# Tile 1's mLSTM query, key and value projections placed among tile 0's groups and reading the same weight chunks, with another order of the first tile's groups

### What does this kernel compute?

```python
h = rms_norm(x, norm_g)
mq, mk, mv, mo, mz, mi, mf, aq, ak, av, az, gm, ga = split(h @ w_in + b_in)   # 5 x 512, 2 x 4, 4 x 512, 2 x 1024
q, k = split(silu(causal_conv4(concat(mq, mk))))             # mLSTM, 4 heads of 128, chunks of 64
h_m  = sigmoid(mo) * rms_norm(mlstm(q, k, mv, mi, mf))
h_a  = band_attention(rms_norm(aq), rms_norm(ak), av)        # 8 heads of 64, own chunk + 8 before
u_m  = (h_m * silu(mz)) @ w_bm
u_a  = (h_a * silu(az)) @ w_ba
y    = x + (sigmoid(gm) * u_m + sigmoid(ga) * u_a) @ w_out
```

### Which lines change?

Tile 1's `mq`, `mk` and `mv` groups go between tile 0's of the same pieces, and take the chunks that tile 0 loaded (`SHARED`). Tile 0's groups get a new order written out one by one; tile 1's `mo` and `mz` are made later. Tile 1's input loads and norms are placed earlier. The position table `SHIFT` gets other values. The relative-bias constants are staged in the memory of the attention keys and no longer in that of the gates, and the waits move with them.

```diff
+SHARED = ((1, "mq"), (1, "mk"), (1, "mv"))
 ...
-    pair("mq", 0, "mo", 0)
-    pair("mk", 0, "mz", 0)
-    for i in range(NP):
+    for name, t, i in (
+        ("mq", 0, 0), ("mo", 0, 0), ("mq", 0, 1), ("mo", 0, 1), ("mq", 1, 0), ("mq", 0, 2), ("mo", 0, 2), ("mq", 1, 1),
+        ("mq", 0, 3), ("mo", 0, 3), ("mq", 1, 2), ("mz", 0, 0), ("mq", 1, 3), ("mz", 0, 1), ("mk", 0, 0), ("mz", 0, 2),
+        ("mk", 1, 0), ("mk", 0, 1), ("mz", 0, 3), ("mk", 1, 1), ("mk", 0, 2), ("mv", 0, 0), ("mk", 1, 2), ("mk", 0, 3),
+        ("mv", 0, 1), ("mk", 1, 3), ("mv", 0, 2), ("mv", 0, 3), ("aq", 0, 0), ("mv", 1, 0), ("aq", 0, 1), ("mv", 1, 1),
+        ("aq", 0, 2), ("mv", 1, 2), ("aq", 0, 3), ("mv", 1, 3), ("az", 0, 0), ("az", 0, 1), ("az", 0, 2), ("az", 0, 3),
+        ("ak", 0, 0), ("av", 0, 0), ("ak", 0, 1), ("av", 0, 1), ("ak", 0, 2), ("av", 0, 2), ("ak", 0, 3), ("av", 0, 3),
+        ("ga0", 0, 0), ("gm0", 0, 0), ("ga0", 0, 1), ("gm0", 0, 1), ("ga0", 0, 2), ("gm0", 0, 2), ("ga0", 0, 3), ("gm0", 0, 3)):
+        g(name, t, i)
+    for i in range(1, NP):
         p = i - 1
-        pair("aq", i, "mv", i)
+        if i > 1:
+            pair("aq", i, "mv", i)
+        else:
+            pair("aq", i, "mo", i)
         pair("ak", i, "av", i)
-        if i == 0:
-            pair("az", 0, "mq", 1)
-            pair("ga0", 0, "mk", 1)
-            pair("gm0", 0, None, 0)
-            continue
-        if i + 1 < NP:
+        if i == 1:
+            pair("wb0", p, "az", i)
+            pair("gm1", p, "ga1", p)
+            pair("wb1", p, "mz", i)
+            pair("wout0", p, "mq", i + 1)
+            pair("wout1", p, "mk", i + 1)
+            pair("ga0", i, "gm0", i)
+        elif i + 1 < NP:
 ...
+    chunks_from = max(at[("tm", 0, "mv", 1)] + 1.2, at[("fm", 0, "mk", 3)] + 5)
 ...
-            light += spread(x, at[("fm", i - 2, "ga1", 3)] - 6 if i > 1 else at[("fm", 0, "mk", 3)], at[("fm", i, "mq", 0)] - 1)
+            light += spread(x, at[("fm", i - 2, "ga1", 3)] - 6 if i > 1 else -1.0, at[("fm", i, "mq", 0)] - 1)
 ...
-            if (s[1], name, c) not in load_of:
+            if (s[1], name) in SHARED:
+                load_of[(s[1], name, c)] = load_of[(0, name, c)]
+            elif (s[1], name, c) not in load_of:
 ...
-        relt = thg[:].bitcast(F32)
+        relt = KTr[:].bitcast(F32)
```

More of the change, by code:

```diff
@@ L254 @@
 SHIFT = {
[14 rows of a table removed]
+    ("ac", "S"): -0.4,
+    ("ac", "S", 0, 2): 0.6,
+    ("ac", "S", 0, 3): -0.2,
+    ("ac", "S", 1): 1.0,
+    ("ac", "S", 1, 2): 1.6,
+    ("an", "S", 0, 0): -0.1,
+    ("aps", "S", 1, 0): -0.6,
+    ("at", 0): 1.1,
+    ("at", 0, 3): 0.4,
+    ("el", 0): -0.1,
+    ("ft", "S"): -0.4,
+    ("ft", "S", "ak", 3): -1.45,
+    ("ft", "m", "mq"): -0.65,
+    ("ft", 0): 0.1,
+    ("ft", 0, "ak", 3): 1,
+    ("ft", 0, "mk"): -0.8,
+    ("ft", 0, "mq"): -0.8,
+    ("ft", 1): -0.1,
+    ("ft", 1, "aq", 2): -0.6,
@@ new lines @@
+    ("ft", 1, "mk"): -0.8,
+    ("ft", 1, "mk", 1): 0.2,
+    ("ft", 1, "mq"): -0.2,
+    ("fu", "S"): -0.2,
+    ("fu", "m", "mk"): 0.4,
+    ("fu", "m", "mq"): -0.6,
+    ("fu", 0): -0.4,
+    ("fu", 0, "mk"): -1.6,
+    ("fu", 0, "mk", 2): 0.4,
+    ("fu", 0, "mq"): -1.4,
+    ("fu", 0, "mq", 3): 2.5,
+    ("fu", 1, "aq", 3): 1,
+    ("fu", 1, "mk"): -1.4,
+    ("fu", 1, "mq"): -1.4,
+    ("fu", 7): 0.2,
+    ("fu", 7, "mq"): -0.25,
+    ("fv", "S"): -0.2,
+    ("fv", "S", "ak", 1): 0.4,
+    ("fv", "S", "aq"): -0.6,
@@ new lines @@
+    ("fv", "S", "aq", 1): -0.6,
+    ("fv", "S", "az"): 3.5,
+    ("fv", "m", "aq"): 2.45,
+    ("fv", 0): -0.1,
+    ("fv", 0, "ak"): -0.1,
+    ("fv", 1, "ak", 3): 2.5,
+    ("fv", 1, "mz"): 0.6,
+    ("fv", 7, "aq"): 1.65,
+    ("gc", "S"): 1.6,
+    ("gc", "m", 0): 7.95,
+    ("gc", 0): -0.1,
+    ("ko", "S"): 2.5,
+    ("ma", 0): -0.4,
+    ("ma", 1, 3): -1.6,
+    ("mb", "S"): -0.6,
+    ("mb", "S", 0): -1.6,
+    ("mb", 1): -0.6,
+    ("mb", 1, 1): -0.2,
+    ("mc", "S"): 1,
+    ("mc", "m", 2): 1.25,
@@ new lines @@
+    ("mc", 0): 0.2,
+    ("mc", 0, 0): 0.3,
+    ("mc", 1, 3): 0.1,
+    ("md", "S"): -0.4,
+    ("md", "S", 0): 1,
+    ("md", 0): -0.1,
+    ("md", 0, 2): 0.4,
+    ("md", 1, 0): 0.4,
+    ("mf", "S"): 0.4,
+    ("mf", 0, 2): -0.4,
+    ("mg", "S", 1): -0.1,
+    ("mg", 0, 1): 0.6,
+    ("mg", 0, 3): 0.4,
+    ("mh", 0): -0.1,
+    ("mh", 1, 2): -0.6,
+    ("mh", 7, 2): -1.05,
+    ("sc", "S", 0): -0.2,
+    ("sc", "S", 0, 2): 0.4,
+    ("sc", "S", 1): 1.4,
+    ("sc", "m"): 0.4,
+    ("sc", "m", 0, 1): 0.2,
@@ L269 @@
+    ("sc", 0, 0, 0): 0.6,
+    ("sc", 1): -0.6,
+    ("sc", 7, 0, 1): 0.2,
+    ("tv", 0, "av"): 0.2,
+    ("tv", 0, "mv"): -0.2,
+    ("tv", 0, "mv", 1): 1.6,
+    ("tv", 1, "av"): -0.2,
+    ("tv", 1, "av", 1): -0.4,
+    ("tv", 1, "mv", 1): -0.6,
     ("xb", "m", 3): -0.8,
+    ("xl", "S", 0): -2.5,
+    ("xl", 0): 1.6,
+    ("xl", 0, 3): -0.1,
 }
@@ L312, in plan @@
         end = at[("gb", i, 0, 0)]
-        light += stretched(a_marks(T), at[("tm", i, "av", 3)] + (3.2 if i else 6), at[("fm", i + 1, "aq", 0)] + 0.9 if i + 1 < NP else end - 1.8)
-        light += stretched(m_marks(T), at[("fm", i, "mz", 3)] - (6 if i == NP - 1 else 7.5) if i else at[("tm", 0, "mv", 1)] + 14, end - 1.6)
+        light += stretched(a_marks(T), at[("tm", i, "av", 3)] + (3.2 if i else 3.5), at[("fm", i + 1, "aq", 0)] + 0.9 if i + 1 < NP else end - 1.8)
+        light += stretched(m_marks(T), at[("fm", i, "mz", 3)] - (6 if i == NP - 1 else 7.5) if i else chunks_from + 9.5, end - 1.6 if i else at[("fm", 1, "aq", 0)])
         if T.last:
@@ L332, in plan @@
     light += [(18, ("al", SM, 0, 0)), (21.1, ("al", SM, 0, 1))]
-    light += spread(a_units_s(S), at[("tm", 0, "av", 3)] + 2.3, at[("fm", 0, "gm0", 3)])
+    light += spread(a_units_s(S), at[("tm", 0, "av", 3)] + 2.3, at[("fm", 1, "ak", 0)])
     light += [(at[("tm", 0, "av", 3)] + 3.5, ("ko", SM, 0))]
-    light += stretched(m_marks(S), at[("tm", 0, "mv", 1)] + 1.2, at[("tm", 0, "mv", 1)] + 13)
+    light += stretched(m_marks(S), chunks_from, chunks_from + 9)
     light = [(p + shift(s), n, s) for n, (p, s) in enumerate(light)]
@@ L1104, in scalar_program @@
                         toff, hf = c4 + (4 if name[1] == "a" else 0), int(name[2])
-                        if t == 0:
-                            W.wait_ge(*at("d_eb", 1))
                         if gates_of(t, hf) == "last":
@@ L1397, in vector_program @@
                                 W.wait_ge(*at("p_s", (SM, 1, 1)))
+                        else:
+                            W.wait_ge(*at("d_eb", 1))
                         kd = KTn[:, c4, 0:NT] if sm else KTv[:, T.slot, c4, 0:NT]
@@ L1492, in vector_program @@
                     j, tk = s[2], s[3]
-                    W.wait_ge(*at("p_sk", key))
+                    W.wait_ge(*at("p_sk", key)); W.wait_ge(*at("d_eb", 1))
                     if j:
```

### What did one profiled run look like?

How to read it: one execution, slowest core, us unless ns; L and a number is a source line. 1 busy time by engine, 2 the same in 40 slices (tenths; PEclk the granted TensorE clock), 3 DMA queues, 4 the chain that set the end, 5 groups by cost and what they waited for, 6 DMA issues and landing times.

```text
span 1273.6 us, 29075 instructions; the slowest of 8 cores (1261.5 to 1273.6 us)
## 1 busy us (share of the span) xinstructions
PE 1189.7 (93%) x8537; PEld 601.3 (47%) x8690; DVE 859.0 (67%) x1678; ACT 758.9 (60%) x1560; POOL 332.5 (26%) x556
## 2 busy tenths in 40 slices
PE   4838889989989999999999999999999999999998
PEld 2413455445445454445545444445545454545453
DVE  3576777836778468874698568864798467875435
ACT  3646767555665666665776555655775666657440
POOL 6114231334311232122221232122221241221313
PEclk9979989999999999999999999999999999999999
DMA  8999773697884657677484757656484656677473
GB/s 181 211 225 196 170 126 93 134 236 185 209 220 126 172 154 187 162 215 199 133 216 135 200 160 192 173 146 191 129 235 129 173 158 174 161 215 205 123 224 126
DMA packets 125671, 222.90 MB, mean 175 GB/s; under 512 B 22272, under 2 KB 24080, under 8 KB 125264
## 3 DMA queue, kind: packets, MB, share of 16 engines
q1 hardware_dynamic: 104304, 197.17, 54.6%
q0 software_dynamic: 20464, 22.59, 12.7%
q10 hardware_dynamic: 752, 1.27, 0.4%
HBM read 201.24 MB, written 40.17 MB: 190 GB/s over the span
## 4 chain that ended last, share of the span: by engine, by line
PE 76%; DVE 6%; issue 6%; DMA 5%; ACT 4%; POOL 1%; SPq 0%; DVEq 0%; ACTq 0%; POOLq 0%; another core or an unknown queue 0%
PE ps_B L783 40%; PE ps_B L793 9%; PE ps_B L959 8%; PE ps_B L971 6%; PE ps_B L884 3%; PE ps_B L900 2%; DVE sb_CA L1319 2%; PE ps_B L774 1%; DMA sb_ybuf<-x_p 1%; DMA sb_ring<-w_all 1%; PE ps_B L804 1%; PE ps_B L767 1%; DMA sb_xin<-x_p 1%; DMA wscr<-sb_ring 1%; DMA sb_scr<-x_p 1%
## 5 line engine op out<-in xcount | busy, mean ns | idle before, releaser
L783 PE MATMUL ps_B<-sb_hT,sb_ring 128*128 128x512 bf16 x2719 | 646.2, 382 | 20.2 <-DVE sb_hT L1234 5.3
L783 PEld LDWEIGHTS ps_B<-sb_hT,sb_ring 128*128 128x128 bf16 x2816 | 261.7, 98 | 305.8 <-issue 23.6
L1172 ACT ACTIVATE sb_PT<-ps_B 128x512 bf16<-128x512 f32 x280 | 151.9, 600 | 54.1 <-PE ps_B L884 54.1
L1319 DVE SCALAR_TENSOR_TENSOR sb_CA<-sb_zr,sb_cpack,sb_CA 128x512 f32<-128x512 bf16 x192 | 149.8, 780 | 21.9 <-POOL sb_zr L1587 6.6
L793 PE MATMUL ps_B<-sb_ring,sb_hT 128*128 128x512 bf16 x498 | 122.5, 386 | 14.3 <-DVE sb_mixT L1338 7.3
L1675 POOL TENSOR_TENSOR sb_mixT<-sb_scr 128x512 bf16<-128x512 f32 x60 | 81.5, 1359 | 207.9 <-DVE sb_scr L1532 187.2
L1112 ACT ACTIVATE sb_thg<-ps_B,sb_bfm_h 128x512 bf16<-128x512 f32 x120 | 83.0, 693 | 68.1 <-PE ps_B L783 64.5
L971 PE MATMUL ps_B<-sb_ring,sb_mixT 128*128 128x512 bf16 x495 | 118.3, 379 | 2.9 <-DVE sb_C_f L1467 1.1
L1532 DVE SCALAR_TENSOR_TENSOR sb_scr<-sb_thg,ps_B 128x512 f32<-128x512 bf16 x116 | 77.1, 683 | 52.0 <-PE ps_B L959 45.8
L1063 ACT ACTIVATE sb_zr<-ps_B,sb_cpack 128x512 bf16<-128x512 f32 x64 | 44.3, 692 | 86.8 <-PE ps_B L783 70.9
L1639 POOL TENSOR_TENSOR sb_rho<-sb_wcol,sb_mhalf 128x4 f32<-128x4 f32 (+1 forms) x34 | 41.0, 1207 | 207.9 <-DVE sb_wcol L1451 205.0
(11 more groups left out here) (258 smaller groups left out, 1818.0 us busy)
## 6 DMA issues: line engine op xcount, KB each, us to landing
sb_ring<-wscr SPq DMA_DIRECT2D x476, 256.0 KB, 4.0
sb_ring<-w_all POOLq DMA_DIRECT2D x68, 256.0 KB, 9.7
wscr<-sb_ring SPq DMA_DIRECT2D x68, 256.0 KB, 8.6
sb_xin<-x_p SPq DMA_DIRECT2D x30, 512.0 KB, 5.1
sb_ybuf<-x_p SPq DMA_DIRECT2D x56, 256.0 KB, 5.0
y_p<-sb_ybuf SPq DMA_DIRECT2D x56, 256.0 KB, 3.7
v_p<-sb_stage SPq DMA_DIRECT2D x8, 256.0 KB, 2.4
k_p<-sb_KTr POOLq DMA_DIRECT2D x2, 1024.0 KB, 7.0
```

Of the source, the lines that this page charges most:

```text
L783: i = pe.matmul(bank(s)[:, 0:NT], lhsT=wv[:, kc, :], rhs=hTv[p][:, kc, 0:NT], start=(kc == 0), stop=(kc == 7))
L1172: act.activation(out=PT[:, o:o + 512], in_=bank(s, n)[:, :], func=AF.Exp, scale=0.125) \
L1319: dve.scalar_tensor_tensor(out=acc, in0=zr[z][:, jt:jt + 512], scalar=cw[:, ch * 4 + jt:ch * 4 + jt + 1], in1=acc, op0=ALU.mult, op1=ALU.a ...
```

### How fast was the old version?

| | before |
|---|---|
| median of 3 executions | 1274.76 us (1274.43 to 1276.71) |
| the profiled execution: own time / span of its slowest core | 1275.12 / 1273.6 us |
| spans of the eight cores | 1261.5 to 1273.6 us |
| TensorE matmul busy | 1189.7 us (93%) |
| VectorE, ScalarE, GpSimd busy | 859.0, 758.9, 332.5 us (67%, 60%, 26%) |
| TensorE clock granted, mean of the cores | 0.985 to 0.989 |
| one tap of the convolution on VectorE (L1319), mean | 780 ns, 192 of them |

### Faster or slower?

The edit cost 1.8% of the run time.

The change makes the kernel slower. Its median is 1298.4 us (1296.2 to 1298.9) against 1274.8 us; the ratio is 1.0181, with a 95% interval of 1.0160 to 1.0202. The forecast was 1260 us, faster. The profiled execution took 1298.4 us, with a span of 1296.9 us on its slowest core; every core is longer than before (1287.8 to 1296.9 us). Some executions of every kernel here, the kernel before included, fall into a second, slower state (one of the four of this kernel, at 1476.6 us, with which the median is 1298.6 us), and they are left out everywhere.

A forecast was written before the change was run, and what follows sets the result against it. The prediction took TensorE as the bound over the whole span, but not while tile 0 begins. About half of 25.4 us idle plus 6 us of clock was won: 1274.8 - 15 = 1260 us, range 1249 to 1273 us.

The forecast's parts named there:

- 25.4 us are idle: From 60 to 120 us, as tile 0 begins, TensorE's matmuls are busy for only 9.35, 10.75 and 14.46 us of 20.
- twelve groups of tile 1: Moved into 60 to 120 us and the stretch ahead, about 1.9 us each, 23 us of work needing no new chunk.
- about half of 25.4 + 6 = 31 us as won, 15 us: From 60 to 120 us, half of 25.4 us idle plus 6 us of low clock was to be won.
- the four input blocks: Tile 1's input loads of 512 KB each, brought forward by the change; no separate time was given for them.
- 6 us of such a price: From 60 to 120 us, granted clocks of 0.93, 0.60 and 0.91 cost about 0.7, 4.3 and 1.3 us more.
- The rival that the prediction named: VectorE and tile 1's input loads delay tile 0, so pauses only move: near 1279 us; chance of slower 0.11.
- Its VectorE half: In the rival, VectorE, already busy 15 of 20 us in the critical stretch, delays tile 0's own norms and convolutions.
- The 25 us of convolution: Convolution work on VectorE that the change brings forward, about 25 us, into a stretch where VectorE is already busy.

### Why was the prediction wrong?

**What was right.** The prediction said that TensorE is not the bound from 60 to 120 us, that 25.4 us are idle there and that twelve groups of tile 1, needing no new chunk, would fill about half. The idle time in that stretch did fall by 12.8 us, to 12.7, but that is not all the twelve groups' doing: TensorE came into the stretch with 14.3 us less work done, and caught up there. The cleaner figure is from a run with tile 1's norms left out, the first loads in their old order, tile 2's first loads sooner and the transposes of tile 0's gates later: there TensorE was idle for 15.5 us, 9.9 us less than before. Fewer new weights were needed too: 27 first loads were issued in the first 120 us, 35 before, and no group waits for one.

**The step that failed.** "So I count about half of 25.4 + 6 = 31 us as won, 15 us" counts only the stretch that gains. To multiply with tile 1's activations so early, TensorE needs them normed and transposed, and the change puts these four transposes between tile 0's first groups, where nothing had waited before. The prediction named the four input blocks as bytes (512 KB each) that are brought forward, and in its rival as loads that delay tile 0; its sum gave the stretch ahead of 60 us no cost. It lost 14.3 us there: TensorE waited 12.0 us for these blocks, and its first transposition came 4.9 us late. The chain of norms is the main cause of the loss: with tile 1's loads, sums and scaling left out and its transposes reading tile 0's blocks, the kernel took 1286.3 us, 0.95% over the kernel before instead of 1.81%, and the idle time of the first 60 us fell from 34.7 to 22.1 us. That run takes the work away together with the waits, so its 11 us are the worth of the whole chain.

**Not the bytes.** With tile 1's loads cut to a thirty-second of their size, the waits for its blocks were 12.1 us against 12.0. The trace of the kernel after shows where they come from: the first block's ready sum of squares stood from 23.2 to 31.75 us behind weight and constant issues and fills on GpSimd, and because tile 1 has two input buffers, the third block's load could be issued only at 33.6 us, when the first had been scaled. No run moved the root or added a buffer, so the share of each link is not shown.

**A second cause, which the prediction did not see, is at 300 us.** The new order has tile 2's query groups follow eight positions sooner after tile 0's last gates, so that its input loads were issued at 290.0 us and later, and ScalarE waited for the first from 293.2 us to its landing at 302.2. TensorE stood for 9.1 us, to 305.9 us. With these two loads issued ten positions sooner, the wait was gone and the kernel took 1292.4 us, ratio 1.0106, 9.6 us less.

**Two smaller ones.** The changed position table puts tile 0's first input block behind two others; TensorE's first work starts at 15.9 us instead of 11.0, and at 11.6 with the old order of loads. That kernel has one time only, 1294.7 us, 1.3% over the kernel before on its chip, so that it is worth some 6 us is a hint and not shown. And idle time has a price in clock: matmul busy time rose by 8.0 us. The prediction counted 6 us of such a price as half won; instead the clock was low in two places, from 40 to 60 us (0.74 of full speed granted) and from 100 to 140 us (0.62 and 0.87). A group of eight matmuls takes 3.57 us right after the start and 1.89 us later. By the Trainium skill, TensorE: Matmul & The Clock Gate, section "What's actually happening", the clock is low by default and activity releases it; the rows agree in that every low stretch follows idle time.

**The rival that the prediction named** was of the right kind, tile 0 held up by tile 1's input and by VectorE, but at 1279 us it was some 20 us short, since it too had no term for a block that is waited for in TensorE's own queue. Its VectorE half is weaker than it looked. The 25 us of convolution are 24 taps of 0.78 us, 18.7 us, and come near 25 only with the eight products behind them. TensorE waits 9.4 us, to 113.7 us, ahead of the transposes of tile 0's gates (the gate step). With 12.5 us of tile 1's convolution taken out of VectorE's work this wait was still 9.2 us, and the kernel took 1295.9 us, ratio 1.0138, an interval (1.0109 to 1.0167) that overlaps that of the change.

**Do these account for the loss?** With the old load order, no norms for tile 1, tile 2's loads sooner and the gate step later, the ratio is 1.0006 (0.9991 to 1.0021): 22 us of the 23 come back. The prediction's 15 us of gain did not appear even then: against the kernel before TensorE was idle for 9.9 us less from 60 to 120 us and for 9.3 us more from 120 to 400 us. What opened these later gaps was not followed. Up to 7 us may be owed to the gate step's new place, which alone gave a ratio of 1.0235 (1.0190 to 1.0280) after 1.0181 (1.0160 to 1.0202), intervals that overlap; the other three edits without it were not run. What remains from 80 to 120 us is a backlog of the light steps behind TensorE; which of VectorE and ScalarE sets it is open, since taking work from VectorE alone, and moving the gate step, both left about 10 us of waits.

### What carries over to other kernels?

Work moved into a hole brings its inputs with it: before counting the hole, follow each new operand back through every queue that makes it, and look at what stands ahead of it in each, at the place where the consumer will be put. Where engines run in program order, an input that is late by a few microseconds stops everything behind its first consumer, so it has to be issued many positions before, even where the bytes are few. And look at its buffer: where a load waits for a buffer that the same chain frees, an earlier place in the queue does not bring it sooner. When an order is changed at the start, check the next tiles' load distances too; here 9.6 of the 24 us lost came 300 us in.

### What did the runs show of the hardware?

- In the first 60 us, among weight transfers (DMA share 0.84 with the cut loads, 0.89 without), two input loads of 16 KB for 128 partitions, issued at 33 and 37 us, took 10.7 and 8.4 us to land; the loads of 512 KB in the same places took 9.0 and 10.4 us. Two more of 16 KB, issued at 15 and 17 us after a stretch with no transfers, took 1.6 and 4.1 us, where those of 512 KB took 6.2 and 8.9 us. So the bytes told in the quiet stretch and not among the weights. The Trainium skill, DMA: Bandwidth & Descriptors, section "Queues, rings and completion order", says that each DMA engine serves its queues in turn, a packet at a time; a load of 16 KB that takes 1.6 us in one place and 10.7 us in another agrees with sharing, and no run here shows the turns themselves.
- GpSimd spent 0.53 us in its own queue on each issue of a weight chunk (six in 3.18 us) and 0.69 us on each of the first (three in 2.08 us), enough for these nine, with five issues of constants and the fills, to hold a 0.19 us step for 8.5 us (the first three had begun 1.4 us before it was ready).
